# Layer-norm token tiles transposed by the DMA crossbar instead of TensorE, on 8 Trainium2 cores

### Which function is being tuned?

```python
hp = _layer_norm(concat([meta, x_prompt]), ln_in_g, ln_in_b)     # L = 0
hs = _layer_norm(x_sample, ln_in_g, ln_in_b)
# _layer(h):
proj = einsum('btd,dc->btc', h, w_in)        # x_lru, g_lru, q, k, v, g_gla, a
...                                          # conv, recurrence, attention
mix = einsum('btc,cd->btd', concat([y_lru, y_gla]), w_out)
h = _layer_norm(ALPHA * h + mix, ln1_g, ln1_b)                   # L = 1
ffn = einsum(silu(h @ wg) * (h @ wu), wd)
h = _layer_norm(ALPHA * h + ffn, ln2_g, ln2_b)
```

### What does the change do?

Each tile's transpose is one DMA from `hb` to `hT` (`dma_start_transpose`), issued by ScalarE right behind the cast of the same tile. The eight TensorE transposes and the eviction are gone for all 34 tiles, and with them their places in TensorE's, ScalarE's and VectorE's order and their PSUM banks. One tile, `(0, 13)`, is issued later than its cast, since its place in `hT` is still read by something else. What waited for TensorE's transpose (the next cast, the later loads into the same memory) now waits for the landing. Landings of the two `hb` buffers count on two new semaphores.

```diff
+        "ld_T0 ld_T1 ...
     def hbuf(L, t):
-        return hb[:, t % 2, :] if L == 0 and t < 5 else hb[:, L, :]
+        return hb[:, hbix(L, t), :]
+    def hbix(L, t):
+        return t % 2 if L == 0 and t < 5 else L
...
 # sync_prog, gpsimd, VectorE before late loads
-        w.wait_ge(*at("mm", "T", 1, 15))
+        w.wait_ge(*at("ev", "T", 1, 15))
...
 # pe_prog: T() and all its calls are gone
-        def T(L, t):
-            ...
-            for k in range(8):
-                i = e.transpose(out=pb[:, 128 * k:128 * k + P], in_=src[:P, 128 * k:128 * k + 128], identity=identb[:P, :P])
-            i.then_inc(*up("mm_done", "mm", "T", L, t))
...
 # act_prog, cast()
             if back is not None:
-                w.wait_ge(*at("mm", "T", *back))
+                w.wait_ge(*at("ev", "T", *back))
             e.activation(out=hbuf(L, t)[:P, :], in_=s[:P, :], func=AF.Copy).then_inc(*up("act_done", "cast", L, t))
-
-        def evT(L, t):
+            if (L, t) != (0, 13):
+                turn(L, t)
+
+        def turn(L, t):
             s, q, P, col = lnsrc(L, t)
-            w.wait_ge(*at("mm", "T", L, t))
             if L == 0 and t >= 13:
                 w.wait_ge(*at("oS", 1))
                 w.wait_ge(*at("gs", 1, 1, 1))
-            pb = ps[:, M.bank("T", L, t), :].bitcast(BF16).rearrange("p (k c) -> p k c", c=128)
-            e.activation(out=hT[:, :, col:col + P], in_=pb[:, :, 0:P], func=AF.Copy).then_inc(
-                *up("act_done", "ev", "T", L, t))
+            w.wait_ge(*at("cast", L, t))
+            e.dma_start_transpose(out=hT[:, :, col:col + P], in_=hbuf(L, t)[:P, :]).then_inc(
+                *land("ld_T%d" % hbix(L, t), "ev", "T", L, t))
...
             fill(n, "t0")
             if nx:
-                evA(0, t_of(n + 1, 0))
-            if n == 3:
-                evA(1, 16)
+                if n == 2:
+                    turn(0, 13)
...
 # dve_prog: evT(), evV() and all their calls are gone
```

More of the change, by code:

```diff
@@ L32 @@
         "ld_x0 ld_x1 ld_x2 ld_x3 ld_x4 ld_r0 ld_r1 ld_r2 sp_h0 sp_h1 sp_h2 sp_h3 sp_h4 sp_r0 sp_r1 sp_r2 "
-        "ld_sc ld_sl ld_S ld_vb st_vs st_gs st_cv st_cx st_osm st_gp ld_f0 ld_f1 ld_f2 ld_f3 ld_wd st_t0 st_t1 ld_gt "
+        "ld_T0 ld_T1 ld_sc ld_sl ld_S ld_vb st_vs st_gs st_cv st_cx st_osm st_gp ld_f0 ld_f1 ld_f2 ld_f3 ld_wd st_t0 st_t1 ld_gt "
         "ld_d0 ld_d1 ld_d2 ld_d3 ld_d4 ld_d5 st_y0 st_y1 st_y2 st_y3 st_y4 st_y5 "
@@ L302, in hbprev @@
         return (0, 3) if UIX[t] == 0 else (1, UO[UIX[t] - 1])
-    def on_act(L, t):
-        return L == 1 or t >= 5 or t % 2 == 0
+    def hbix(L, t):
+        return t % 2 if L == 0 and t < 5 else L
     def xrows(t):
@@ L947, in pe_prog @@
         w.wait_ge(*at("identb"))
-        for t in range(5):
-            T(0, t)
         for n in range(NB):
@@ L976, in pe_prog @@
                     zproj(n, 1)
-                if c == 2 and n >= 2:
-                    T(1, p - 2)
             for hp in range(2):
@@ L987, in pe_prog @@
                         proj(wt, 0, 128, small, ps[:, b, 0:32], nm + "s", hp)
-                if hp == 0 and n >= 2:
-                    T(1, p - 1)
             fill(n, "k")
@@ L1007, in pe_prog @@
                     fill(n, "t0")
-                    if nx:
-                        T(0, t_of(n + 1, 0))
-                    if n == 3:
-                        T(1, 16)
             if n == 0:
@@ L1052, in pe_prog @@
                 if i == 1:
-                    if nx:
-                        T(0, t_of(n + 1, 1))
                     if n >= 1:
                         wout(p + 2)
-                        T(1, p)
                 if i == 2:
@@ L1063, in pe_prog @@
                     yt(4 * n + 1)
-            if n >= 1:
-                T(1, p + 1)
             if n == 0:
@@ L1077, in pe_prog @@
                 if c == 1:
-                    if nx:
-                        T(0, t_of(n + 1, 2))
                     yt(4 * n + 2)
-                if c == 3 and nx:
-                    T(0, t_of(n + 1, 3))
             if n == 0:
@@ L1092, in pe_prog @@
                 wout(16)
-        T(1, 10)
-        T(1, 11)
         for k, (f, t) in enumerate(FEARLY):
@@ L1098, in pe_prog @@
                 wout((12, 13, 0, 14, 15)[k])
-            if k in (3, 4, 6, 7):
-                T(1, (12, 13, 0, 14, 15)[k - 3])
         for f, t in FLATE:
@@ L1140, in evT @@
                 w.wait_ge(*at("gs", 1, 1, 1))
-            pb = ps[:, M.bank("T", L, t), :].bitcast(BF16).rearrange("p (k c) -> p k c", c=128)
-            e.activation(out=hT[:, :, col:col + P], in_=pb[:, :, 0:P], func=AF.Copy).then_inc(
-                *up("act_done", "ev", "T", L, t))
+            w.wait_ge(*at("cast", L, t))
+            e.dma_start_transpose(out=hT[:, :, col:col + P], in_=hbuf(L, t)[:P, :]).then_inc(
+                *land("ld_T%d" % hbix(L, t), "ev", "T", L, t))
         for t in range(5):
             cast(0, t)
-            if on_act(0, t):
-                evT(0, t)
         w.wait_ge(*at("pvec"))
@@ L1368, in act_prog @@
         fill = filler(fsilu)
-        def evA(L, t):
-            if on_act(L, t):
-                evT(L, t)
         for n in range(NB):
@@ L1384, in act_prog @@
             xl(n, 2)
-            if n >= 2:
-                evA(1, p - 2)
             xl(n, 3)
@@ L1389, in act_prog @@
             exps(n, 1)
-            if n >= 2:
-                evA(1, p - 1)
             fill(n, "k")
@@ L1460, in act_prog @@
                 fill(n, "b%d" % i)
[L1461 to L1465, removed]
                 if (i, n) in ((2, 1), (1, 2), (1, 3)):
@@ L1473, in act_prog @@
                 cast(1, p + 2)
-            if n >= 1:
-                evA(1, p + 1)
             gelu(n, 0)
@@ L1481, in act_prog @@
             if nx:
-                evA(0, t_of(n + 1, 2))
                 cast(0, t_of(n + 1, 3))
@@ L1485, in act_prog @@
             fill(n, "gg2")
-            if nx:
-                evA(0, t_of(n + 1, 3))
             gelu(n, 3)
@@ L1496, in act_prog @@
         e.activation(out=hT[:, :, TX:TX + NS], in_=hT[:, :, ME:ME + NS], func=AF.Copy).then_inc(*up("act_done", "hTs"))
-        evA(1, 10)
         cast(1, 11)
-        if on_act(1, 11):
-            evT(1, 11)
         for k, (f, t) in enumerate(FEARLY):
@@ L1504, in act_prog @@
                 cast(1, (12, 13, 0, 14, 15)[k - 2])
-            if k in (3, 4, 6, 7):
-                evA(1, (12, 13, 0, 14, 15)[k - 3])
         for f, t in FLATE:
@@ L1546, in stats @@
                 *up("dve_done", "st", L, t))
[L1548 to L1555, removed]
         def mix(u):
@@ L1583, in dve_prog @@
                 fin(0, t - 1)
-            if t >= 3 and not on_act(0, t - 2):
-                evT(0, t - 2)
         w.wait_ge(*at("pvec"))
@@ L1772, in dve_prog @@
         fill = filler(fmul)
-        def evV(L, t):
-            if not on_act(L, t):
-                evT(L, t)
         def samp_kv(hp, half):
@@ L1806, in dve_prog @@
             cums(n, 1)
-            if n >= 2:
-                evV(1, p - 2)
             conv(n, 2)
@@ L1811, in dve_prog @@
             conv(n, 3)
-            if n >= 2:
-                evV(1, p - 1)
             qk(n, 1)
@@ L1835, in dve_prog @@
             fill(n, "t0")
-            if nx:
-                evV(0, t_of(n + 1, 0))
             igate(n, 2)
@@ L1841, in dve_prog @@
                 fin(0, t_of(n + 1, 1))
-            if n == 3:
-                evV(1, 16)
             vev(4 * n + 3)
@@ L1887, in dve_prog @@
                     if nx:
-                        evV(0, t_of(n + 1, 1))
                         stats(0, t_of(n + 1, 2))
                     if n >= 1:
-                        evV(1, p)
                         mix(p + 2)
@@ L1913, in dve_prog @@
             fill(n, "gg0")
-            if n >= 1:
-                evV(1, p + 1)
             yl(n, 1)
@@ L1919, in dve_prog @@
             fill(n, "gg1")
-            if nx:
-                evV(0, t_of(n + 1, 2))
             ytev(4 * n + 2)
@@ L1925, in dve_prog @@
             yl(n, 3)
-            if nx:
-                evV(0, t_of(n + 1, 3))
             ytev(4 * n + 3)
@@ L1942, in dve_prog @@
         M.same(("Sfin",), ("Sf", 1))
-        evV(1, 10)
-        evV(1, 11)
         w.wait_ge(*at("mm", "gg", 3, 3))
@@ L1951, in dve_prog @@
                 fin(1, (12, 13, 0, 14, 15)[k - 1])
-            if k in (3, 4, 6, 7):
-                evV(1, (12, 13, 0, 14, 15)[k - 3])
         for f, t in FLATE:
```

### Where does the old version spend its time?

One profiled execution on the slowest core, in us unless ns is written; L12 is line 12 of the kernel. 1 busy time (PEld: TensorE's weight loads), 2 busy tenths in 40 slices (PEclk: granted clock), 3 DMA queues, 4 the chain that ended last, 5 costly groups with the idle time before them and its releaser, 6 DMA issues.

```text
span 899.8 us, 13203 instructions; the slowest of 8 cores (885.4 to 899.8 us)
## 1 busy us (share of the span) xinstructions
PE 796.5 (89%) x4360; PEld 403.2 (45%) x4360; DVE 504.5 (56%) x789; ACT 335.7 (37%) x575; POOL 256.3 (28%) x333
## 2 busy tenths in 40 slices
PE   0588687986999896999999989999999999999993
PEld 0244243642354343444444444756666644444441
DVE  5596869687974565773455536422222236565564
ACT  1457564547636424643542542311211201211211
POOL 3522622264121343321123301211100013433433
PEclk9999699798989997999999999999999999999997
DMA  7998650453566653816426742699974153232211
GB/s 195 193 173 171 167 165 12 129 117 94 118 154 137 149 108 80 178 37 149 93 48 151 153 108 94 158 190 176 190 137 75 21 193 115 94 116 96 72 71 47
DMA packets 50337, 110.79 MB, mean 123 GB/s; under 512 B 7440, under 2 KB 25568, under 8 KB 49760
## 3 DMA queue, kind: packets, MB, share of 16 engines
q0 software_dynamic: 11456, 39.56, 27.5%
q1 hardware_dynamic: 33488, 65.56, 23.5%
q10 hardware_dynamic: 5328, 4.85, 1.6%
HBM read 116.95 MB, written 32.61 MB: 166 GB/s over the span
## 4 chain that ended last, share of the span: by engine, by line
PE 68%; DVE 12%; issue 6%; DMA 6%; ACT 4%; POOL 1%; DVEq 0%; ACTq 0%; SPq 0%; POOLq 0%
PE ps L942 30%; PE ps L1119 18%; PE ps L774 6%; PE ps L806 4%; PE ps L779 4%; DMA s_wgu<-wgu 2%; DMA g_d<-s_gst 2%; DVE s_bst L1542 2%; DVE s_X L1574 2%; PE ps L926 1%; PE ps L789 1%; DMA s_b<-ln_in_b 1%; DVE s_X L1577 1%; DVE s_U L1624 1%; PE ps L826 1%
## 5 line engine op out<-in xcount | busy, mean ns | idle before, releaser
L942 PE MATMUL ps<-s_hT,s_wgu 128*128 128x512 bf16 (+3 forms) x1760 | 320.7, 342 | 10.3 <-DVE s_Rr L1563 4.5
L942 PEld LDWEIGHTS ps<-s_hT,s_wgu 128*128 128x128 bf16 x1760 | 172.3, 99 | 150.6 <-issue 24.5
L1119 PE MATMUL ps<-s_wd,s_gT 128*128 128x512 bf16 (+1 forms) x748 | 161.8, 379 | 1.1 <-DVE s_gT L1770 1.1
L1366 ACT ACTIVATE s_stmp<-ps 128x512 f32<-128x512 f32 (+3 forms) x110 | 56.7, 515 | 165.3 <-PE ps L942 156.6
L774 PE MATMUL ps<-s_hT,s_win 128*128 128x512 bf16 (+3 forms) x488 | 106.3, 373 | 9.1 <-ACT s_hT L1142 4.7
L1119 PEld LDWEIGHTS ps<-s_wd,s_gT 128*128 128x128 bf16 (+1 forms) x748 | 72.6, 97 | 90.2 <-issue 2.3
L1770 DVE TENSOR_TENSOR s_gT<-s_stmp,ps 128x346 bf16<-128x346 f32 (+3 forms) x73 | 38.9, 532 | 128.6 <-PE ps L942 120.3
L627 POOL DMA_DIRECT2D s_wgu<-wgu x50 | 28.5, 569 | 191.9 <-PE ps L942 139.6
L1516 ACT ACTIVATE s_dres<-s_dres,s_rs 128x512 f32<-128x512 f32 (+1 forms) x34 | 25.8, 806 | 142.9 <-POOL s_rs L752 142.9
L1770 DVE TENSOR_TENSOR s_gst<-s_stmp,ps 128x512 bf16<-128x512 f32 x37 | 25.4, 686 | 84.4 <-ACT s_stmp L1366 47.9
L774 PEld LDWEIGHTS ps<-s_hT,s_win 128*128 128x128 bf16 (+1 forms) x488 | 43.1, 101 | 65.3 <-issue 27.0
(11 more groups left out here) (164 smaller groups left out, 973.1 us busy)
## 6 DMA issues: line engine op xcount, KB each, us to landing
s_wgu<-wgu POOLq DMA_DIRECT2D x50, 512.0 KB, 7.5
h_d<-s_Rr SPq DMA_DIRECT2D x17, 512.0 KB, 5.0
s_dres<-h_d SPq DMA_DIRECT2D x16, 512.0 KB, 3.6
y_p<-s_dres SPq DMA_DIRECT2D x32, 256.0 KB, 2.1
h_d<-s_X SPq DMA_DIRECT2D x15, 512.0 KB, 3.9
s_Rr<-h_d SPq DMA_DIRECT2D x15, 512.0 KB, 5.7
s_X<-xp SPq DMA_DIRECT2D x14, 512.0 KB, 4.8
s_wd<-wd POOLq DMA_DIRECT2D x11, 512.0 KB, 15.6
```

The lines of the kernel that those rows point to most:

```text
L942: m = e.matmul(ps[:, b, 0:N], lhsT=wgu[:, x, g, k, :], rhs=hT[:, k, c0:c0 + N], start=(k == 0), stop=(k == 7))
L1119: t = e.matmul(ps[0:P, b, :], lhsT=gT[:, f, c0:c0 + P], rhs=wd[:, f, 512 * half:512 * half + 512], start=(f == 0), stop=(f == NF - 1))
L1366: e.activation(out=stmp[:, 0:N], in_=ps[:, M.bank("gu", f, t, 0), 0:N], func=AF.Silu).then_inc(*up("act_done", "ev", "gu", f, t, 0))
```

### What were the times without the change?

| what | value |
|---|---|
| time, median of 3 (lowest to highest) | 903.08 us (898.32 to 905.86) |
| profiled execution: span of its slowest core, core 0 | 899.8 us |
| spans of the eight cores in it | 885.4 to 899.8 us |
| busy share of the span, TensorE / VectorE / ScalarE / GpSimd | 89 / 56 / 37 / 28% |
| 0 to 45 us (start): TensorE / ScalarE busy, DMA share | 13.56 / 13.20 us, 0.86 |
| 45 to 130 us (block 0): the same | 67.00 / 53.69 us, 0.78 |
| 130 to 205 us (block 1): the same | 63.60 / 39.95 us, 0.33 |
| 205 to 270 us: the same | 55.42 / 36.91 us, 0.51 |
| 420 to 500 us: the same | 79.69 / 31.34 us, 0.45 |
| 600 to 720 us (FFN): the same | 120.00 / 23.64 us, 0.70 |
| chain of waits, TensorE's longest: for the casts `s_hb` | 38.8 us in 9 waits, longest 18.3 us |
| chain that ended last: TensorE, of which the transposes | 68%, 1.2% |

### What was predicted before the run?

TensorE was taken to bound about 205 to 720 us, the chain from statistics to projection the first two blocks and every block's start. Sum: 903 - 11 + 14 + 5 = 911 us, 8 in 10 between 890 and 945.

### What happened to the run time?

Slower: a run takes 10.2% more time than it did.

The changed kernel is slower. Beside the kernel before (902.36 us, median of 5) it took 1006.55 us, median of 5 (990.50 to 1087.43); the ratio is 1.102, 95% interval 1.097 to 1.108, so about 92 us (0.102 of 902). The profiled execution took 1006.55 us, with a span of 1005.0 us on its slowest core, core 3.

A forecast was written before the change was run, and what follows sets the result against it.

The forecast's parts named there:

- A crossbar transpose lands in 5 to 6 us, so 3 to 4 us more at each of four handovers, about 14 us: At the start and three block boundaries: estimated 5 to 6 us from issue to landing, adding about 14 us in all.
- What ScalarE pays to issue one, with the extra traffic, 5 us: First two blocks: issue cost above the lost 1.02 us eviction delays ScalarE's later work; with 8.6 MB more queued, 5 us.
- 11 us come off TensorE: Transposes leaving TensorE: at most about 20 us off the end; the chain that ended last holds 11 us, so 11 counted.
- Should it hold back the weight stream, 930 or more: Slower case: a transpose costs ScalarE several microseconds or holds back weight loads, ending at 930 or more; no separate chance.
- All landings hidden but one or two, 888 us: Faster case: tiles leave right behind the cast, most of 20 us comes off, 888 us; faster by over 1% given 0.20.

### Why was the prediction wrong?

**The main cause.** The time rose by 10.2% (interval 9.7 to 10.8%), about 92 us, and more than half of it is the start: the first five tiles of normalised tokens, transposed by DMA, stood behind the loads of the projection weights. A full tile travels as 1,024 packets of 256 bytes, and from 30 to 60 us the queue that carries them got about one packet through for each packet of the other queues (1,425 against 1,431 on the slowest core, 0.73 to 0.92 to one on the others), of which a third to a half were of 4 or 8 KB. The first projection began at 74.5 to 107.8 us instead of 32.6 to 36.5. With these five tiles alone back on TensorE the kernel took 950.95 us, ratio 1.048, so 49 of the 92 us were gone. With four of them copied by plain DMAs of as many packets and no crossbar, the start was about as late (76 to 92 us); with the same bytes in packets of 1 KB it was 42 to 67 us; with the weights held back, 43 to 51 us. So the number of packets and the weight stream beside them are shown to be the cause; that the engines alternate between the queues packet by packet fits all three runs and was not isolated.

**"A crossbar transpose lands in 5 to 6 us, so 3 to 4 us more at each of four handovers, about 14 us": the step that failed.** The median landing was 5.5 us, as estimated. At the three block boundaries the size of the wait was about right: with the start on TensorE, TensorE stood 8 to 9 us more there in all than before (four cores read), though from the end of the cast to the projection only 2.4 to 3.9 us were added in all. At the start it was far off: the fourth and fifth tile took 17 to 52 us to land, and 39 to 72 us were lost on each core before the first projection, where 3 to 4 were counted. The estimate went by the landing of transfers with large packets, as a matter of bytes and of how busy the engines are. What counted is the number of packets and what other queues have waiting, and at the start the weight loads are queued one behind the other, down to the output weights, beside which, with the start on TensorE, the first tile turned during the first block still took 16 to 27 us.

**"What ScalarE pays to issue one, with the extra traffic, 5 us": mis-sized.** After the start the issue took 1.3 us in the median, hardly more than the eviction of 1.02 us that it replaced. But it stands right behind the cast, in the chain of square, gate and statistics, where ScalarE had no slack: at one such place VectorE's wait for the square grew from 0.62 to 2.20 us. Put into the kernel before with no DMA, a second copy of about that length behind 29 casts cost 16 us (920.58 against 902.79 us, ratio 1.018). That is a rough size, as the copy held TensorE's transposes back as well. The prediction called this its dearest unknown and gave it too little.

**"11 us come off TensorE": not seen.** On the slowest core of the changed kernel, core 3, TensorE's busy time fell by 7.1 us (797.0 to 789.9), though 22.7 us of transposes went. Of the difference, 9.2 us are in four large groups of matmuls, the same in number and longer at a lower granted clock: in the first three blocks of 512 tokens it was 0.84, 0.79 and 0.93 on that core, against 0.84, 0.87 and 0.94 before (means of a clock that is at either half or full speed, 1.2 or 2.4 GHz). With the start on TensorE its waits there summed to 133 us instead of 85, at a clock of 0.83, 0.82 and 0.91, so part of what it no longer had to do came back as slower matmuls. The Trainium skill, "TensorE: Matmul & The Clock Gate", says under "What's actually happening" that the throttled state is the default and activity releases it. The trace agrees in direction: more waits, a lower clock.

**"Should it hold back the weight stream, 930 or more": said, but as a tail.** The range ended at 945 us, and the kernel took 92 us more than before. The direction was right, the likeliest case not. And it came mainly the other way round: TensorE waited for the tiles, which stood behind the weights. The weights were held back too on the slowest core (a load issued at 28.4 us landed at 58.3, before at 38.5), but its first projection, at 107.8 us, waited for the last tile.

**"All landings hidden but one or two, 888 us": no.** The tiles do leave earlier, but the cast behind them waits for the landing when a norm has one buffer. With the start on TensorE, ScalarE waited 6.65 us so in the first block, on the slowest core; with another buffer for that tile the block was 4 us shorter and the time the same (948.01 us).

**What stays open.** Of the 43 us that remain with the start on TensorE, ScalarE's issue may explain about 16 and the landings at the boundaries at most about 9. The rest was not isolated. A candidate that the trace shows and no run tested: the stores of gated tiles share ScalarE's queue with the transposes, and VectorE's wait for them grew from 11.8 to 30.1 us on core 3, and from 5 to 20 in the median over the cores. How much of the start the crossbar itself adds to the packets and the weights is open too.

### What carries over to other kernels?

Before a small tile is moved by DMA in the middle of a chain, count its packets on each DMA engine, not its bytes alone, and look what other queues have waiting at that moment: here 64 packets on each engine took 17 to 52 us beside the weights, and 16 packets with the same bytes 8 to 25 us. Read the landing from the stage where the transfer will stand, not from a median over the kernel. An issue on a compute engine is an instruction of its fixed order: look for a place where that engine waits anyway, rather than right behind what feeds it (this was not tried here).

### What did the runs show of the hardware?

- A crossbar transpose of 128x1024 bf16 landed in 3.1 us at the least and 52.2 us at the most over the eight cores, and its issue held ScalarE's queue from 1.14 to 18.9 us. A plain DMA of the same bytes beside the same weights was issued in 0.60 to 0.69 us. Why the issue is so long on five of the cores was not tested.
- On some cores the transposes' packets took more of the engines under load than plain ones of their size. On core 3, 1,425 packets held 52.0% of 16 engines for 30 us, which is 175 ns each, and the engines moved 116 GB/s. Over the cores, from 30 to 60 us, it was 111 to 183 ns with 116 to 149 GB/s on cores 3, 4 and 5, but 29 to 52 ns with 195 to 242 GB/s on the five others. Plain copies in pieces of 256 bytes took 24 to 28 ns with 190 to 219 GB/s on all eight; from 36 to 60 us they read, on the slowest core, as below.

```profile
DMA packets 3674, 4.54 MB, mean 189 GB/s; under 512 B 2898, under 2 KB 2898, under 8 KB 3477
...
q10 hardware_dynamic: 1564, 0.39, 11.3%
```

- So on three cores the weight stream was slower beside the crossbar's transposes than beside plain copies (one execution of each), and these three are among the four that start late (97 to 108 us against at most 92 with plain copies). It comes on top of the waiting; what it costs was not measured by itself.
